# The first two weight panels behind the two middle norms: split in high and low parts instead of unsplit fp32

**Trace summary.** How to read it: one execution, slowest core, us unless ns; L and a number is a source line. 1 busy time by engine, 2 the same in 40 slices (tenths; PEclk the granted TensorE clock), 3 DMA queues, 4 the chain that set the end, 5 groups by cost and what they waited for, 6 DMA issues and landing times. The chain is left out here.

```text
span 438.3 us, 6034 instructions; the slowest of 8 cores (437.1 to 438.3 us)
## 1 busy us (share of the span) xinstructions
PE 423.7 (97%) x2103; PEld 284.8 (65%) x2103; DVE 364.4 (83%) x532; ACT 330.6 (75%) x480; POOL 32.3 (7%) x55
## 2 busy tenths in 40 slices
PE   7899999999999999989999999999999999999994
PEld 7899986666778736656656666546654665566653
DVE  3576849979766589879899999689996988999994
ACT  4575457668766678589989999789674798999983
POOL 1033312000112100000000000200020000000010
PEclk9899999999999999999999999999999999999999
DMA  7999999999998658999999999999999999999961
GB/s 182 311 345 283 327 332 335 330 302 340 330 336 261 195 193 219 302 316 335 329 334 305 337 339 327 299 337 336 320 318 336 327 316 325 301 342 338 320 235 28
DMA packets 37601, 131.75 MB, mean 301 GB/s; under 512 B 4857, under 2 KB 5193, under 8 KB 37362
## 3 DMA queue, kind: packets, MB, share of 16 engines
q1 hardware_dynamic: 37184, 130.91, 93.1%
q10 hardware_dynamic: 386, 0.45, 0.3%
HBM read 128.58 MB, written 2.76 MB: 300 GB/s over the span
## 5 line engine op out<-in xcount | busy, mean ns | idle before, releaser
L1181 DVE TENSOR_TENSOR w_lo<-w_raw,w_hi 128x1024 fp32r<-128x1024 f32 x97 | 119.1, 1258 | 18.9 <-ACT w_hi L855 18.7
L855 ACT ACTIVATE w_hi<-w_raw 128x1024 fp32r<-128x1024 f32 x97 | 99.9, 1053 | 29.5 <-PE ps L498 11.8
L496 PE MATMUL ps<-w_hi,h_hi 128*73 128x512 f32 (+1 forms) x196 | 78.2, 399 | 1.5 <-DVE w_lo L1181 1.1
L1181 DVE TENSOR_TENSOR w_lo_keys<-w_raw_keys,w_hi 128x1024 fp32r<-128x1024 f32 x58 | 69.4, 1218 | 10.9 <-ACT w_hi L855 10.9
L497 PE MATMUL ps<-w_hi,h_lo 128*73 128x512 f32 (+1 forms) x196 | 77.2, 394 | 0.0
L855 ACT ACTIVATE w_hi<-w_raw_keys 128x1024 fp32r<-128x1024 f32 x58 | 59.9, 1051 | 11.7 <-PE ps L498 11.6
L498 PE MATMUL ps<-w_lo,h_hi 128*73 128x512 f32 (+1 forms) x144 | 56.6, 393 | 0.0
L496 PEld LDWEIGHTS ps<-w_hi,h_hi 128*73 128x73 f32 (+1 forms) x196 | 27.9, 142 | 20.8 <-issue 3.2
L498 PE MATMUL ps<-w_lo_keys,h_hi 128*73 128x512 f32 (+1 forms) x102 | 40.1, 393 | 0.0
L1181 DVE TENSOR_TENSOR w_lo<-w_raw,w_hi_more 128x1024 fp32r<-128x1024 f32 x30 | 36.0, 1218 | 2.7 <-ACT w_hi_more L855 2.7
L497 PEld LDWEIGHTS ps<-w_hi,h_lo 128*73 128x73 f32 (+1 forms) x196 | 28.0, 143 | 15.6
(11 more groups left out here) (216 smaller groups left out, 796.8 us busy)
## 6 DMA issues: line engine op xcount, KB each, us to landing
w_raw<-in_w_all SPq DMA_DIRECT2D x84, 512.0 KB, 19.2
w_raw_keys<-in_w_all SPq DMA_DIRECT2D x60, 512.0 KB, 19.2
w_raw<-in_w_ret SPq DMA_DIRECT2D x45, 512.0 KB, 18.0
w_raw_more<-in_w_all SPq DMA_DIRECT2D x20, 512.0 KB, 19.4
w_raw_keys<-in_w_ret SPq DMA_DIRECT2D x17, 512.0 KB, 16.1
x_tokens<-in_x_tokens SPq DMA_DIRECT2D x1, 2560.0 KB, 25.0
w_raw<-in_x_feat SPq DMA_DIRECT2D x8, 266.0 KB, 8.3
w_raw_keys<-in_states SPq DMA_DIRECT2D x3, 512.0 KB, 19.4
```

Of the source, the lines that this page charges most:

```text
L496: pe.matmul(out, xh, wh, start=first, stop=False)
L855: fn(split(w)[0], raw(w), ACT.Copy).then_inc(hi_ready, 1)
L1181: tt(split(w)[1], raw(w), split(w)[0].bitcast(F32), ALU.subtract).then_inc(lo_ready, 1)
```

**Timings so far.**

| | before |
|---|---|
| time, median of 3 | 441.24 us (439.86 to 442.26) |
| profiled execution, time | 440.08 us |
| profiled execution, span of the slowest core | 438.3 us |
| granted TensorE clock, cores | 0.993 to 0.999 |
| TensorE matmuls busy | 423.7 us (97%) |
| VectorE busy | 364.4 us (83%) |
| ScalarE busy | 330.6 us (75%) |
| DMA queue q1, share of 16 engines | 93.1% |
| low parts of panels on VectorE | about 1.22 us each |
| high parts of panels on ScalarE | about 1.05 us each |

**Computes.**

```python
def trunk(x, ...):
    ...
    f, s = conv_ffn(h, ...)              # layer 0, FFN
    x = x + f
    h = rms_norm(x, norm_mix[1])         # first middle norm (norm 2 of the kernel)
    m, s = shortconv_mixer(h, ...)       # bg, cg, xin = split(h @ w_in, 3)
    x = x + m
    h = rms_norm(x, norm_ffn[1])         # second middle norm (norm 3)
    f, s = conv_ffn(h, ...)              # up, gate = split(h @ w_in, 2)
    x = x + f

def rms_norm(x, g):
    y = x * lax.rsqrt(jnp.mean(x * x, axis=-1, keepdims=True) + NORM_EPS)
    return y * g
```

**Change tried.**

`WHOLE` loses the first two panels of the short convolution mixer (`W_SC`) and the first two of the second FFN (`W_FFN[1]`). What goes by that list follows: `hi` and `lo` are done for these four panels, `main` multiplies them by `three`, the first product behind the two norms waits for `h_lo` instead of `h_gained`, and the four panels take buffers in the ring of high parts. The last two panels of both FFNs remain unsplit.

```diff
-WHOLE = [w + p for w in (W_SC, W_FFN[1]) for p in range(2)] + [w + FFN_PANELS - 2 + p for w in W_FFN for p in range(2)]
+WHOLE = [w + FFN_PANELS - 2 + p for w in W_FFN for p in range(2)]
```

**Forecast.** The bound was taken as the chain through the norm, then VectorE's low parts. Losses of 0.75 and 0.8 us plus 0.25 for the reciprocal made some 1.8 us, giving 443.0 us, range 441.2 to 445.4.

**Outcome.** Run time stayed within half a per cent, up by 0.24%.

| | before | after |
|---|---|---|
| time, median of 20 runs side by side | 440.62 us | 441.66 us |
| ratio after / before | | 1.0024, 95% interval 1.0012 to 1.0035 |
| span of the profiled execution | 438.3 us | 439.3 us |
| TensorE matmuls busy | 423.7 us | 422.7 us |
| VectorE busy | 364.4 us | 368.4 us |

The changed kernel is slower by 1.04 us, a quarter of a per cent. The ratio is that of the fast executions: two of the 20 of each kernel, between 456 and 475 us, were slow (those of the changed kernel with a granted clock of 0.931 on two cores), and without them both medians are the same within 0.02 us.

The account below looks back on a forecast made before the run.

Parts of the forecast that it names:

- the loss behind the two norms: VectorE's added second low part delays TensorE's first product of the third panel: 0.75 us behind norm 2, 0.8 behind norm 3.
- the late reciprocal: Reciprocal of the root mean square, queued behind VectorE's low parts, about 1.2 us later, delaying ScalarE's first scaled copy: 0.2 to 0.3 us.
- TensorE's saving: Three split products replace one fp32 product, 0.69 against 0.86 us: 0.7 us saved for each norm, but not reached.
- The first panel's low part: On VectorE ahead of the update of x, where it waits for TensorE about 1 us: costs at most 0.2 us.
- ScalarE's four further high parts: Four further copies on ScalarE fit into its idle time at the norms; no cost was put on them.
- A delay behind norm 2: The third panel's 0.75 us delay is not made good, with VectorE full up to the next norm.
- The other way that was forecast: VectorE has slack ahead of both norms and catches up, leaving TensorE's 0.7 us for each norm: 439.8 us; chance of faster 0.05.

**Why the prediction was right in its main mechanism and too high in its size.**

The prediction was 443.0 us, some 1.8 us of loss; the loss is 1.04 us (ratio 1.0024, 1.0012 to 1.0035). What failed is the size of the sum: the loss behind the two norms, put at 0.75 and 0.8 us, measured 0.48 and 0.60 by the start of the third panel's first product (0.54 and 0.53 when counted from the gain in front of it), and the late reciprocal, put at 0.25 us more, added nothing of its own. The time of 441.66 us lies within the range given, 441.2 to 445.4. Of the 1.3 us between 443.0 and 441.66, 0.6 come from the time that the forecast added to, 441.24 us from three runs, where 20 runs gave 440.62.

**The main cause, shown.** At each middle norm (norms 2 and 3 of the kernel) the second panel's low part (the fp32 panel less its high part) comes to stand on VectorE between the gain of h's second half and that half's low part, and the low part of the third panel comes behind both. TensorE's first product of the third panel therefore starts 3.25 us after the start of that gain instead of 2.71 us: 0.54 us lost at the one norm and 0.53 at the other, and about 1.0 us in all. With the second panels alone split the kernel took 441.51 us, with the first alone 440.37, beside 440.4 before. The kernel before with one unused VectorE operation of the same length in that place showed 3.24 us and took 441.22. With all four panels split but that low part made earlier, where VectorE waits for TensorE, the distance was 2.72 us and the kernel took 439.92.

**TensorE's saving is not reached: right.** The forecast was that three split products are shorter than one in fp32 (0.69 against 0.86 us), but that the third panel waits for its low part. So it is: with all four panels split and the second low part out of the way, TensorE waited 0.66 us for the third panel's low part, where it waited 0.18 in the kernel before.

**The first panel's low part costs at most 0.2 us: right.** With the first panels alone split, the time from the third panel behind norm 2 to the third behind norm 3 was 48.56 us against 48.52 before. The low part fills 1.00 us in which VectorE waited for TensorE.

**ScalarE's four further high parts fit into its idle time: right as far as the time shows.** The kernel with all four panels split and the one low part moved makes them all and took 439.92 us beside 440.4.

**The loss behind each norm, put at 0.75 and 0.8 us: the term was too large.** The order of operations was right (gain, low part of the second panel, low part of h's second half, which is `h_lo`, low part of the third panel), but the sum added their durations. The trace shows that VectorE starts the next operation before the record of the last one ends, when it waits for nothing: the low part from 287.11 has a duration of 1.22 us, and the next operation starts at 288.24, after 1.13; the gain and `h_lo` have 0.46 us, and the next starts after 0.38 and 0.37. With three such handovers in the chain, the sum by durations is some 0.25 us too long at each norm. By starts it comes out as measured: the added 1.13 us less the 0.59 us that VectorE waited before (from 286.79 + 0.38 to 287.76) is 0.54 us. The Trainium skill, Vector Engine (DVE) Microarchitecture Reference, section Measured stream behaviour on trn2, gives, for streams of 32-bit integers, 1.0417 ns for a column and some 75 ns for an instruction once they overlap in the queue. By that an estimate is 1.14 us for 1024 columns and 0.38 for 292; the trace agrees, with 1.13 and 0.37 to 0.38 in fp32.

**The late reciprocal, put at 0.2 to 0.3 us more: wrong.** The forecast had the reciprocal of the root mean square late by a whole low part, 1.2 us, and ScalarE's first scaled copy with it. It stands in VectorE's queue behind the low parts, and those are late only by what the idle time did not take up. In the changed kernel

```profile
295.43 0.15 DVE L1190 RECIPROCAL r_own<-rms 73x1 f32<-73x1 f32 x1
...
344.55 0.15 DVE L1190 RECIPROCAL r_own<-rms 73x1 f32<-73x1 f32 x1
```

where the kernel before had

```profile
294.96 0.15 DVE L1190 RECIPROCAL r_own<-rms 73x1 f32<-73x1 f32 x1
...
343.46 0.15 DVE L1190 RECIPROCAL r_own<-rms 73x1 f32<-73x1 f32 x1
```

It comes 0.47 and 1.09 us later, just as the third panel's products (0.48 and 1.08). It is part of the same delay and not one on top. ScalarE's wait for it behind norm 3 grew from 3.3 to 3.8 us, and nothing behind it is later for that: from the third panel behind norm 3 (338.02 and 339.10) to the last norm's reciprocal (433.9 and 435.0) both kernels take 95.9 us, so nothing was added or made good behind it.

**A small term was missed.** Behind norm 3 TensorE waits 0.15 us for the first half's `h_lo`, which the unsplit product did not need. From the third panel behind norm 2 to that behind norm 3 the changed kernel takes 0.60 us more, of which 0.53 is the longer way from the second half's gain to the third panel. The other 0.07 may be this wait; no run shows it alone.

**A delay behind norm 2 is not made good: right.** The third panel behind norm 2 is 0.48 us late, and the transposition in norm 3 0.49 us (332.70 against 332.21). The forecast's reason was that VectorE is full, and it is busy 25.97 of 26 us between the norms in both kernels. The trace bears this out at the end of that way, where TensorE waits for one of VectorE's low parts, first in the kernel before, then in the changed one:

```profile
328.94 0.45 PE L496 MATMUL ps<-w_hi,z_hi 128*73 128x512 f32 x1 [0.22 <-DVE w_lo L1181]
```

```profile
329.42 0.46 PE L496 MATMUL ps<-w_hi,z_hi 128*73 128x512 f32 x1 [0.21 <-DVE w_lo L1181]
```

No run isolates it, though, and TensorE had little room itself: from 291 to 330 us it stood in the kernel before for only 0.5 us in waits. The other way that was forecast, that VectorE catches up and leaves TensorE's saving and 439.8 us, did not happen.

**What to carry to other kernels.**

Where an operation is added to a queue, ask first what it stands before: the same low part cost next to nothing in time in which its engine waited, and half of its length (0.54 of 1.13 us) between a norm and the first product that hangs on it. Count a chain on VectorE by the starts of consecutive operations, not by their durations, and take off the wait that the added operation fills. Here everything behind it in the queue was late by that same remainder once, not once more for each consumer.

**What the runs showed of the hardware.**

- VectorE's operations without a wait between them overlap by about 0.08 us in the records: 1.22 us long and 1.13 apart at 128 x 1024, 0.46 long and 0.38 apart at 128 x 292.
- The unused subtraction of 73 x 1024 took 1.21 us and the one of 128 x 1024 1.22: 73 or 128 partitions made no difference beyond 0.01 us.
- At a granted clock of 0.99 or more, an fp32 product of 512 columns stands as two records that start 0.43 us apart, so that the next product starts 0.86 us after it; three fp32r products start 0.23 us apart and take 0.69 us.
